# Split activations as reversed 8-token pieces: the order in which TensorE reads a row

**Profile.** How to read it: one execution, slowest core, us unless ns; L and a number is a source line. 1 busy time by engine, 2 the same in 40 slices (tenths; PEclk the granted TensorE clock), 3 DMA queues, 4 the chain that set the end, 5 groups by cost and what they waited for, 6 DMA issues and landing times. The chain is left out here.

```text
span 4281.2 us, 66086 instructions
## 1 busy us (share of the span) xinstructions
PE 4220.8 (99%) x24994; PEld 3891.0 (91%) x24994; DVE 3370.4 (79%) x3918; ACT 1387.6 (32%) x1596; POOL 953.6 (22%) x848
## 2 busy tenths in 40 slices
PE   7999999999999999999999999999999999999998
PEld 6888888989989888888789999999999999999998
DVE  5776766888888845555898988977786989999996
ACT  4222222222222233123223666623333323333332
POOL 1212221100100020011121333344441222222223
PEclk9999999999999999999999999999999999999999
DMA  6888897798888996989844998999997989999995
GB/s 225 304 296 304 294 312 254 254 286 288 288 286 291 308 329 219 310 288 340 291 163 151 346 351 347 366 384 376 376 366 278 353 331 371 371 382 379 372 366 196
DMA packets 395180, 1326.29 MB, mean 310 GB/s; under 512 B 29472, under 2 KB 202528, under 8 KB 279360
## 3 DMA queue, kind: packets, MB, share of 16 engines
q1 hardware_dynamic: 298352, 892.67, 60.2%
q0 software_dynamic: 62224, 391.99, 23.3%
q10 hardware_dynamic: 34496, 40.37, 2.7%
HBM read 1130.49 MB, written 328.53 MB: 341 GB/s over the span
## 5 line engine op out<-in xcount | busy, mean ns | idle before, releaser
L1215 ACT ACTIVATE w_hi<-w_raw 128x2048 fp32r<-128x2048 f32 x432 | 826.2, 1913 | 1582.8 <-PE bank L878 1408.8
L1658 DVE TENSOR_TENSOR w_lo<-w_raw,w_hi 128x2048 fp32r<-128x2048 f32 x432 | 997.6, 2309 | 247.8 <-ACT w_hi L1215 244.7
L876 PE MATMUL bank<-x_split,w_hi 128*128 128x352 f32 (+1 forms) x3072 | 1063.1, 346 | 15.2 <-DVE w_lo L1658 14.6
L877 PE MATMUL bank<-x_split,w_hi 128*128 128x352 f32 (+1 forms) x3072 | 1060.9, 345 | 0.0
L878 PE MATMUL bank<-x_split,w_lo 128*128 128x352 f32 (+1 forms) x3072 | 1056.5, 344 | 0.0
L876 PE MATMUL bank<-x_hi,w_hi 128*128 128x264 f32 (+1 forms) x2688 | 863.8, 321 | 1.2 <-DVE kT L1707 1.2
L877 PE MATMUL bank<-x_lo,w_hi 128*128 128x264 f32 (+1 forms) x2688 | 862.8, 321 | 0.0
L878 PE MATMUL bank<-x_hi,w_lo 128*128 128x264 f32 (+1 forms) x2688 | 862.6, 321 | 0.0
L877 PE MATMUL bank<-x_split_o,w_hi 128*128 128x352 f32 x2048 | 657.0, 321 | 0.0
L876 PE MATMUL bank<-x_split_o,w_hi 128*128 128x352 f32 x2048 | 655.2, 320 | 0.8 <-DVE z_group L2089 0.8
L878 PE MATMUL bank<-x_split_o,w_lo 128*128 128x352 f32 x2048 | 654.5, 320 | 0.0
(11 more groups left out here) (333 smaller groups left out, 4186.9 us busy)
## 6 DMA issues: line engine op xcount, KB each, us to landing
v_rows<-v_blocks SPq DMA_DIRECT2D x128, 1024.0 KB, 10.5
w_raw<-u_blocks SPq DMA_DIRECT2D x128, 1024.0 KB
w_raw<-v_blocks SPq DMA_DIRECT2D x128, 1024.0 KB
w_raw<-w_proj SPq DMA_DIRECT2D x112, 1024.0 KB
u_raw_a<-u_blocks SPq DMA_DIRECT2D x99, 1024.0 KB, 8.4
u_rows<-u_turned_a SPq DMA_DIRECT2D x396, 256.0 KB, 5.6
g_scratch<-g_chunk SPq DMA_DIRECT2D x11, 2048.0 KB, 11.2
z_scratch<-z_stage POOLq DMA_DIRECT2D x112, 176.0 KB
```

The source lines that it names most:

```text
L876: pe.matmul(dst, whi, xhi, start=start, stop=False)
L877: pe.matmul(dst, whi, xlo, start=False, stop=False)
L1215: act.activation(WH[s][:, :], RAW[s][:, :], ACT.Copy).then_inc(w_hi, 1)
L1658: dve.tensor_tensor(WL[s][:, :], RAW[s][:, :], WH[s][:, :].bitcast(F32), ALU.subtract).then_inc(w_lo, 1)
```

**Old kernel.**

| | us |
|---|---|
| median of 3 executions | 4276.99 (4272.01 to 4285.82) |
| the profiled execution, its span | 4281.2 |
| TensorE matmul busy | 4220.8 (99%), 24994 matmuls |
| TensorE weight loads | 3891.0 (91%) |
| VectorE busy | 3370.4 (79%) |
| ScalarE busy | 1387.6 (32%) |
| DMA | 310 GB/s on average |

**Task.**

```python
def hybrid_layer(h, ...):
    u = rmsnorm(h, norm1_w)
    proj = u @ w_in + b_in                        # 2048 -> 14368 columns
    ...
    merged = sigmoid(g_a) * mlstm_branch(...) + sigmoid(g_b) * conv_branch(...)   # each ends in @ (2048 x 2048)
    h = h + merged @ w_o
    return h + peer(rmsnorm(h, norm2_w), peer_w_q, peer_sub_keys, peer_u, peer_v)

def peer(u, w_q, sub_keys, expert_u, expert_v):   # per block of 128 tokens
    qry = tb @ w_q
    ...                                           # top 16 of 128 x 128 keys for each of 8 heads
    z = einsum('thed,td->the', expert_u[eidx], tb)
    act = gates * gelu(z)
    return einsum('the,thed->td', act, expert_v[eidx])
```

**Modification.** Plain rows `XH` and `XL` and the interleaved `XS` and `XSO` all become rows of 8-token pieces in reversed order: the last piece of the row lies first in memory, and within a piece tokens go upward. A matmul still takes tokens in their order, so it reads 32 bytes upward and then jumps back 64. Rows of `XS` are 512 tokens long (2048 bytes); those of `XSO` hold 352 tokens and are padded to 384 (1536 bytes); those of `XH` and `XL` stay 528 tokens long (2112 bytes). ScalarE and VectorE write the splits through the same views, and `row_free` and `tile_free` follow the new sizes.

```diff
-PIECE = 16
-ROWS = 12
-TILES = 3
+PIECE = 8
+ROW_O = 384
...
-    (XSO, VG1, VG2), e13 = lay(xh_at, [("x_split_o", [P, (2 * KT + TILES - 1) // TILES, 2, ROWS, TILES, PIECE], F32R),
-                                       ("v_row1", [P, D], F32), ("v_row2", [P, D], F32)])
+    (XSO, VG1, VG2), e13 = lay(xh_at, [("x_split_o", [P, 2 * KT, ROW_O], F32R), ("v_row1", [P, D], F32), ("v_row2", [P, D], F32)])
...
-    XS = place("x_split", [P, groups, 2, T // (2 * PIECE), TILES, PIECE], F32R, xh_at)
-    def piece_tile(x, kk, lo, n):
-        t = 2 * kk + lo
-        return x[:, t // TILES, :, 0:n // (2 * PIECE), t % TILES, :].rearrange("p i j e -> p j i e")
+    XS = place("x_split", [P, 2 * KT, T], F32R, xh_at)
+    def in_pieces(a):
+        return a.rearrange("p (q e) -> p q e", e=PIECE)
+
+    def from_end(row):
+        return in_pieces(row)[:, ::-1, :]
 
     def x_s(kk, lo, n=T):
-        return piece_tile(XS, kk, lo, n)
+        return from_end(XS[:, 2 * kk + lo, :])[:, 0:n // PIECE, :]
 
     def x_o(kk, lo):
-        return piece_tile(XSO, kk, lo, NT)
-
-    def in_pieces(a):
-        return a.rearrange("p (j i e) -> p j i e", i=2, e=PIECE)
+        return from_end(XSO[:, 2 * kk + lo, 0:NT])
+
+    def x_a(x, kt, c0=0, n=L):
+        return from_end(x[:, kt, :])[:, c0 // PIECE:(c0 + n) // PIECE, :]
 
     def row_free(kk):
-        end = 4 * T * TILES * ((2 * kk + 1) // TILES + 1)
-        return (end - 1) // (4 * L) + 1
+        return (4 * T * (2 * kk + 2) - 1) // (4 * L) + 1
...
             def rows_of(kt, c0, n):
-                return XH[:, kt, c0:c0 + n], XL[:, kt, c0:c0 + n]
+                return x_a(XH, kt, c0, n), x_a(XL, kt, c0, n)
...
-                act.activation(XH[:, kt, :], R1[:, kt, :], ACT.Copy).then_inc(x_hi, 1)
+                act.activation(x_a(XH, kt), in_pieces(R1[:, kt, :]), ACT.Copy).then_inc(x_hi, 1)
...
-                    dve.tensor_tensor(XL[:, kt - 1, :], R1[:, kt - 1, :], XH[:, kt - 1, :].bitcast(F32), ALU.subtract).then_inc(x_lo, 1)
+                    dve.tensor_tensor(x_a(XL, kt - 1), in_pieces(R1[:, kt - 1, :]), x_a(XH, kt - 1).bitcast(F32), ALU.subtract).then_inc(x_lo, 1)
```

More of the change, by code:

```diff
@@ L250, in encoder_block @@
     assert e13 <= dd
-    (XSO, VG1, VG2), e13 = lay(xh_at, [("x_split_o", [P, (2 * KT + TILES - 1) // TILES, 2, ROWS, TILES, PIECE], F32R),
-                                       ("v_row1", [P, D], F32), ("v_row2", [P, D], F32)])
+    (XSO, VG1, VG2), e13 = lay(xh_at, [("x_split_o", [P, 2 * KT, ROW_O], F32R), ("v_row1", [P, D], F32), ("v_row2", [P, D], F32)])
     assert e13 <= raw_at
-    groups = (2 * KT + TILES - 1) // TILES
-    XS = place("x_split", [P, groups, 2, T // (2 * PIECE), TILES, PIECE], F32R, xh_at)
-    assert 4 * groups * T * TILES <= raw_at - xh_at
-    def piece_tile(x, kk, lo, n):
-        t = 2 * kk + lo
-        return x[:, t // TILES, :, 0:n // (2 * PIECE), t % TILES, :].rearrange("p i j e -> p j i e")
+    XS = place("x_split", [P, 2 * KT, T], F32R, xh_at)
+    assert 4 * 2 * KT * T <= raw_at - xh_at
+    def in_pieces(a):
+        return a.rearrange("p (q e) -> p q e", e=PIECE)
+    def from_end(row):
+        return in_pieces(row)[:, ::-1, :]
     def x_s(kk, lo, n=T):
-        return piece_tile(XS, kk, lo, n)
+        return from_end(XS[:, 2 * kk + lo, :])[:, 0:n // PIECE, :]
     def x_o(kk, lo):
-        return piece_tile(XSO, kk, lo, NT)
-    def in_pieces(a):
-        return a.rearrange("p (j i e) -> p j i e", i=2, e=PIECE)
+        return from_end(XSO[:, 2 * kk + lo, 0:NT])
+    def x_a(x, kt, c0=0, n=L):
+        return from_end(x[:, kt, :])[:, c0 // PIECE:(c0 + n) // PIECE, :]
     def row_free(kk):
-        end = 4 * T * TILES * ((2 * kk + 1) // TILES + 1)
-        return (end - 1) // (4 * L) + 1
+        return (4 * T * (2 * kk + 2) - 1) // (4 * L) + 1
     N_EARLY = sum(row_free(k) < KT for k in range(KT))
     def tile_free(kk):
-        end = 4 * 2 * ROWS * PIECE * TILES * ((2 * kk + 1) // TILES + 1)
-        return (TILES * ((end - 1) // (4 * T * TILES)) + TILES - 1) // 2 + 1
+        return (4 * ROW_O * (2 * kk + 2) - 1) // (4 * T) // 2 + 1
     (ZG1,), e14 = lay(dd + 2 * row, [("z_group1", [P, GJ, NT], F32)])
@@ L920, in _ @@
                 for bank, c0 in ((A[2], 0), (A[3], HALF)):
-                    m = mm3(bank[0:32, 0:HALF], wgh[:, kt, :], wgl[:, kt, :], XH[:, kt, c0:c0 + HALF], XL[:, kt, c0:c0 + HALF],
+                    m = mm3(bank[0:32, 0:HALF], wgh[:, kt, :], wgl[:, kt, :], x_a(XH, kt, c0, HALF), x_a(XL, kt, c0, HALF),
                             kt == 0, kt == KT - 1)
@@ L925, in _ @@
                 wcol = slice(kt * P, kt * P + P)
-                m = mm3(bk[0][:, :], WH[0][:, wcol], WL[0][:, wcol], XH[:, kt, NM:L], XL[:, kt, NM:L], kt == 0, kt == KT - 1)
+                m = mm3(bk[0][:, :], WH[0][:, wcol], WL[0][:, wcol], *rows_of(kt, NM, T), kt == 0, kt == KT - 1)
             m.then_inc(w_used, 1)
@@ L1690, in _ @@
                     dve.wait_ge(x_hi, kt)
-                    dve.tensor_tensor(XL[:, kt - 1, :], R1[:, kt - 1, :], XH[:, kt - 1, :].bitcast(F32), ALU.subtract).then_inc(x_lo, 1)
+                    dve.tensor_tensor(x_a(XL, kt - 1), in_pieces(R1[:, kt - 1, :]), x_a(XH, kt - 1).bitcast(F32), ALU.subtract).then_inc(x_lo, 1)
             dve.wait_ge(x_hi, KT)
-            dve.tensor_tensor(XL[:, KT - 1, :], R1[:, KT - 1, :], XH[:, KT - 1, :].bitcast(F32), ALU.subtract).then_inc(x_lo, 1)
+            dve.tensor_tensor(x_a(XL, KT - 1), in_pieces(R1[:, KT - 1, :]), x_a(XH, KT - 1).bitcast(F32), ALU.subtract).then_inc(x_lo, 1)
             lo(1, 1)
@@ L1916, in split @@
                     else:
[L1917 to L1920, removed]
+                        dve.scalar_tensor_tensor(x_s(k, 1), in_pieces(src(k)), col[:, scale, k:k + 1], h, ALU.mult, ALU.subtract
+                                                 ).then_inc(x_lo, 1)
             def r2tile(k):
```

**Forecast.** The prediction took TensorE to bound the kernel, with only the time per column able to change. From 4277 us it took off 48 (22 in the projection, 26 in the stages already in pieces), giving 4229 us, range 4130 to 4310.

**After the run.** The edit cost 1.2% of the run time.

| | before | after |
|---|---|---|
| median | 4279.44 us (4 runs) | 4331.44 us (4 runs, 4328.07 to 4333.14) |
| ratio | 1 | 1.0125, interval 1.011 to 1.0139 |
| the profiled execution, its span | 4281.2 us | 4330.4 us |

The change makes the kernel 52 us slower, 1.25%: little, but clear of the noise, as the slowest run before (4285.82 us) is 42 us under the fastest after. The stretches of the kernel after that answer to the earlier trace rows, and one more, follow (length, busy us and instructions of each engine, granted clock, DMA share, GB/s).

What follows compares the result with a forecast made beforehand.

Steps and rivals of the forecast that it cites:

- TensorE sets the end, and the change can only move the time of a column: Whole kernel: TensorE is busy nearly throughout; every count and shape is kept, so only the time per column can change.
- VectorE would let through no more than 5% in the last stage: Last stage: VectorE is busy 189.08 of 200 us, so about 5% is all the gain it lets through there.
- The projection, which has no pieces today, gets at least the rate of pieces: Projection, plain rows before: 2.80 million columns each gain 0.008 ns by going to pieces, 22 us less.
- in proportion to the columns: All matmuls: 8 to 10% is lost against 0.417 ns a column at 2.4 GHz, growing with the column count.
- A further 1% for the stages already in pieces: Stages behind the projection, already in interleaved 16-token pieces: reversed pieces save an estimated further 1%, 26 us.
- Each break between pieces costs something: Way to slower (slower had 0.20): 0.5 ns per piece; 44 pieces add 140 us on 352-column matmuls alone, 4420 us.

**Why the prediction was wrong.**

The forecast was 4229 us, in a range from 4130 to 4310, with 0.65 on faster; measured were 4331.44 us, 52 us slower than before, outside the range and on the other side.

**The main cause.** The kernel is bound by TensorE, and the new order of addresses makes its matmuls slower: 163.3 ns for 158.2 with the 352 columns of the last stage (31 us more), 233.4 for 229.0 with 512 columns after the projection (13 us), 8 us in the 512-column matmuls of the projection, 4 us net in the products of 352 tokens with `u`, the stage before the last; other matmuls gave 6 us back. Three measured times split the 52 us, each part known to some 7 us either way. With the padded rows of the last stage moved up by 128 bytes and the order unchanged, the kernel took 4310.34 us and that stage 160.0 ns a matmul: the place of these rows costs 21 us. With the reversal undone altogether, so that all rows are plain, it took 4299.71 us: the reversed order costs another 11 us. The last 21 us lie between plain rows and the three interleaved rows of before. How much of these is the interleaving and how much the distance to the weights is not separated: the interleaved kernel with its split weights 384 bytes higher took 4308.15 us, more than the plain one, of which only one distance was tried. That the padding makes all rows begin at one place is true, and the place was a bad one: 352 modulo 512 bytes from the weight tiles, where the stage before has 480.

**TensorE sets the end, and the change can only move the time of a column.** Right. Before and after it was busy in the whole of every stretch looked at but the one beside the gathers (197.61 and 198.05 of 200 us), and the times from each matmul's start to the next add up to the 49 us between the profiled spans. That VectorE would let through no more than 5% in the last stage was not put to the test, as there was no gain.

**"The projection, which has no pieces today, gets at least the rate of pieces", 22 us less.** This step failed, and with it the premise of the whole forecast. It took the lower time per column of the interleaved kernel as a property of pieces, and gave it to any pieces. In the projection the 264-column matmuls stayed (659.6 and 659.8 us in all) and the 512-column ones rose from 624.9 to 632.5. The step also compared a mean over a mixed stretch of 400 us with two pure ones. The matmuls of 512 plain columns, taken alone, stood at 231.8 ns against 229.0 in pieces, worth 8 us over all 2688 of them; the other 14 us were to come from the 264-column matmuls, of which no row had a time in pieces. Nor is the time above 2.4 GHz "in proportion to the columns": in the kernel before it is 11.8 ns for 264 plain columns (121.8 for 110.0) and 18.5 for 512 (231.8 for 213.3), which is why a stretch with two short matmuls in three looked slow per column.

**A further 1% for the stages already in pieces, 26 us less, called an estimate though "how a reversed order acts no row shows".** Nothing carried this term, and it was wrong in sign: these stages took 48 us more. Most of the miss lies here. With nothing to carry it the term belonged at zero, with a range open to both sides.

**"Each break between pieces costs something", the way to slower.** Right in direction (0.20 stood on slower), not in mechanism, and 4331 is far from its 4420 us. Reversed pieces of 16 tokens, half the jumps, were slower still (4350.64 us), and plain rows with no jump at all took 160.3 ns in the last stage against 160.0 for 44 reversed pieces at the better place. But the same 8-token pieces interleaved in the old layout cost 316 us (4595.97 us). No one price for each break fits these; there are good and bad orders of addresses.

**What a matmul's time depends on.** With all activations of the changed kernel left in place and only the split weights (with some small tables) moved by 384 bytes, the last stage fell from 163.3 to 160.0 ns and the stage before rose from 160.0 to 163.3. In a stretch of 300 us of the stage before the last, weight loads are busy all the time beside the matmuls, and the distance of the two addresses is part of a matmul's time. The projection shows its period: rows 64 bytes further from their weights with each k-tile, times that repeat after four k-tiles (256 bytes), and a series of 512-column times (235.8, 230.8, 240.0, 233.4 ns) that moves by two k-tiles when the weights move by 384 bytes. So it was in the kernel before: the same move of the weights there cost 28 us (4308.15 us). The Trainium skill, page "TensorE: Matmul & The Clock Gate", section "Step-by-step: what each phase is for", says that loading the next tile's weights takes no read bandwidth from the running matmul. These traces do not bear that out for float32r operands: moving the weights alone changes the stream's rate by 2%, though what is short then was not measured. The same page of the Trainium skill, section "Wait — 56ns, not 53.3ns?", has a start-to-start time of the columns at 2.4 GHz plus about 2.5 ns. By it 352 columns would take an estimated 149.2 ns; the traces do not agree, as no layout in these runs came under a mean of 157.9.

**What stays open.** Which rule of the hardware turns an order of addresses into 158, 160, 163 or 180 ns. The distance explains the last stage against the one before, but not why 512 reversed columns stayed at 233.4 ns when the weights moved while 352 columns rose by 3.3, nor why reversed pieces of 16 lose 4 ns in one stage and none in the other. Modulo 256 only two distances were tried with reversed and with interleaved rows, and only one with plain rows behind the projection, so the comparisons of one order with another hold for the places that each had. With plain rows even the same addresses gave two levels in the last stage, 161.1 ns up to a start delayed to 244 ns and 160.0 behind it; what is kept over such a delay is not known. Whether a clash of the two reads in the memory is behind it all was inferred from the weights' part in it, not measured by itself.

**What to carry to other kernels.**

Where TensorE streams without a gap, the layout and the absolute placement of its two operands are worth measuring as such: here moves of 128 and 384 bytes with the order unchanged were worth 21 and 28 us in 4300, and an interleaving with the wrong piece 316 us. A mean that does not move is no proof that a place does not count: look at the single k-tiles. Divide a stretch by its matmuls, stage by stage, and compare it with the columns at the granted clock; a pattern that repeats over the k-tiles tells that addresses are behind the excess. Do not carry the rate of one layout over to another that looks like it, and when a layout wins, check that it isn't its distance from the weights that won.

**What the runs showed of the hardware.**

- A float32r matmul of 352 columns with a new weight tile each time took 157.9 to 164.0 ns in seven of the eight kernels and 180 to 182 ns in one, at a granted clock of 1.00, where 352 columns at 2.4 GHz are 146.7 ns. Single k-tiles reached 202 ns.
- In the changed kernel stretches of 192 matmuls without a wait took 160.0 ns each in the products with `u` (VectorE busy 51 to 79%) and 163.3 in the last stage (89 to 93%), to 0.1 ns, with the DMA share from 0.73 up: the other engines' and the DMA's traffic left no mark on it.
- With plain rows the same matmuls of the last stage took 161.1 ns or 160.0, and changed over at a start delayed to 244 ns.
- The place of the weight tiles relative to the streamed row changed the time by 3.3 ns with reversed rows and by about 3 ns with interleaved ones, and did nothing with 512 reversed columns of `x_split`. In the projection, whose rows step by 64 bytes against the weights, the pattern over the k-tiles has a period of 256 bytes and moved by 128 bytes when the weights moved by 384, in both kernels.
- Plain upward rows of 2048 bytes gave the best 512-column time of all, 226.9 ns; the plain rows of the projection, 2112 bytes long, took 231.8 ns.
